# Four of the ten V additions beside block B's masks become TensorE products with diagonals

## The chip, the cores and the metric

The kernel runs on one core of a Trainium2 chip. A time is the device time of that core in microseconds (us). Four compute engines work beside each other: PE (TensorE, with its weight load PEld), DVE (VectorE), ACT (ScalarE) and POOL (GpSimd); SP (SyncE) issues plain DMAs, POOL also issues the gathering ones. Every engine works through its own instructions in order and waits on semaphores.

## The reference, cut to what matters

256 tokens of width 2048 go through two layers. Each layer ends in a PEER expert mixer: every token picks 128 of 16384 experts (8 heads x 16), each with a row of U and a row of V.

```python
def block_fn(args):              # 128 tokens at a time: block A, block B
    xb, eb, gb = args
    u = u_tab[eb]
    h = jnp.einsum("thkd,td->thk", u, xb)
    coef = gb * jax.nn.gelu(h, approximate=False)
    return jnp.einsum("thk,thkd->td", coef, v_tab[eb])
x = layer_norm(ALPHA * x + peer(...), ...)
```

## The kernel before, in words

The 256 tokens are two blocks of 128, `tb` = 0 (A) and 1 (B), one token to a partition. In each layer's mixer U rows are gathered and dotted first. Then the sum over V is split by columns:

- The upper half of the columns (1024 to 2047) is done densely. For each block a matrix of coefficients over all 16384 experts is built (`mix[0]`, `mix[1]`), and then PE multiplies all of V's upper halves with it (`weigh`, L924). SP streams these halves in pieces of 512 KB through four buffers (`all_v`).
- The lower half is gathered. For each of the 128 slots of each block (256 in all, `TILES`) POOL gathers a tile of 128 half rows, one to a token (4 KB each), into one of six ring tiles (`add_tile`, `G_RING` = 6), and DVE adds it, times the coefficient of its token, to a sum in PSUM (`add`, L1651). The even tiles belong to block A, the odd ones to block B. The last twelve (`TAIL`) come after the dense part; of these PE adds six with diagonals that ACT makes (L1256, L941).

The matrix of block B is built in 16 rounds (`ROUNDS`) of four sets (`SETS`) of two tokens. DVE makes the masks of a set (`mask_round`, L1671, one instruction for a set), for which it waits until PE has used the set of the round before; ACT (sets 0 and 1, L1234) or POOL (sets 2 and 3, L610) weighs it with the coefficients; PE multiplies (`mix_round`, L856: two products of 128x128 for a set); ACT copies each pair of sets to `mix[1]` (`take_round`, L1157). Round 0's masks are made ahead of the loop, while PE still sets up the sum's banks with ALPHA * x (`residual`, L718: four products of 128x512, after which it signals `x_scaled`).

DVE's order in this stage is written out by hand: masks of round 0, wait for `x_scaled`, add 0, masks of round 1, add 1, and so on up to add 9 (`FIRST_ADDS` = 10), then rounds 10 to 15 with masks alone, and after them the rest of the additions. POOL's order is: gathers 0 to 5, and in each of the rounds 0 to 9 the weighing of two sets and one gather (L597), which waits until the addition that held its ring tile is done (`g_used`). After the last round PE does `residual` for the upper half and begins the dense stream.

One matrix product of f32 stands in the trace as two MATMUL records: the four products of `residual` are eight records of L718.

Of the kernel before, what the change touches and what calls it, by code (L numbers as in the profile page):

```python
# [23 lines left out]
ACT = mybir.ActivationFunctionType  # L24
AX_X = mybir.AxisListType.X

P = 128
# [5 lines left out]
G_RING = 6  # L33
# [2 lines left out]
SETS = 4  # L36
PAIR = 2
FIRST_ADDS = 10
TAIL = 12
OPEN_GATHERS = 24  # L40
DOUBLE = 2
# [14 lines left out]
def build(nc, x, conv_w_in, conv_b_in, conv_w_dw, conv_b_dw, conv_ln_g, conv_ln_b, conv_w_out, conv_b_out,  # L56
          attn_w_kv, attn_w_q, attn_w_o, peer_w_q, peer_sub_keys, peer_u, peer_v, ln_g, ln_b, out):
    _, S, D = x.shape
    KC = D // P
    TB = S // P  # L60
    W = conv_w_dw.shape[1]
# [9 lines left out]
    HALF = D // 2  # L71
    TILES = TB * SLOTS
    ADDS = TILES - TAIL // TB
    BATCHES = P // BATCH
    ROUNDS = P // (SETS * PAIR)
    LOOP_ADDS = (TILES - TAIL) // G_RING // 2 * 2 * G_RING
    V_COPIES = (LOOP_ADDS - OPEN_GATHERS) // G_RING
# [11 lines left out]
    Q = D // 512  # L89
# [18 lines left out]
    with ExitStack() as ctx:  # L108
        def sb(name, shape, dt=F32):
            return ctx.enter_context(nc.sbuf_tensor(name, shape, dt))  # L110

        def sem(name):
            return ctx.enter_context(nc.semaphore(name))

        ps = ctx.enter_context(nc.psum_tensor("ps", [P, 8, 512], F32))
# [9 lines left out]
        ident = sb("ident", [P, P])  # L125
# [5 lines left out]
        NB_IN = 2 * KC  # L131
        vec_at = nc.sbuf_base
        vec = sb("vec", [P, NB_IN + 3 * KC])
        taps = sb("taps", [P, W * KC])
        stats = sb("stats", [P, TB, Q, 6])
        mv = sb("mv", [P, TB, 2])
        lnv = sb("lnv", [P, TB, 3])
# [5 lines left out]
        coef = sb("coef", [P, TB, SLOTS])  # L143
# [81 lines left out]
        g_row = [sem(f"g_row{i}") for i in range(G_RING)]  # L225
        v_all = [sem(f"v_all{i}") for i in range(D_RING)]
        v_last = [sem(f"v_last{i}") for i in range(2)]
        vec_t, vec_taken = sem("vec_t"), sem("vec_taken")
# [27 lines left out]
        g_used, d_used = sem("g_used"), sem("d_used")  # L256
        tail_row = [sem(f"tail_row{i}") for i in range(TAIL)]
        tail_diag, tail_sum = sem("tail_diag"), sem("tail_sum")
        dense_stats = sem("dense_stats")
        gelu_done, coef_done = sem("gelu_done"), sem("coef_done")  # L260
        slot_ready, slot_taken = sem("slot_ready"), sem("slot_taken")
        hot_made, hot_ready = sem("hot_made"), sem("hot_ready")
# [5 lines left out]
        x_scaled, dense_sum = sem("x_scaled"), sem("dense_sum")  # L268
# [65 lines left out]
        def add_tile(k):  # L334

            if k < 4:
                return work[:, 16384 + k * HALF:16384 + (k + 1) * HALF]
            return more_add[:, k - 4, :]
# [17 lines left out]
        def tail_weight(j):  # L356

            return work[:, TAIL * HALF + j // TB * P:TAIL * HALF + (j // TB + 1) * P]

# [24 lines left out]
        def _(sp):  # L384
# [84 lines left out]
            sp.wait_ge(d_used, D_RING + NKEY)  # L469
            sp.wait_ge(tail_row[TAIL - 5], 16)  # L470
            for p in range(PANELS):
# [23 lines left out]
        def _(pool):  # L495
# [30 lines left out]
            for layer in range(LAYERS):  # L526
# [67 lines left out]
                def gather_add(n):  # L594

                    pool.wait_ge(g_used, layer * ADDS + n + 1)
                    pool.indirect_dma_start(  # L597
# [8 lines left out]
                for r in range(ROUNDS):  # L606
                    for m in range(SETS // 2, SETS):
# [4 lines left out]
                                           op=ALU.mult).then_inc(set_weighed_pool, 1)  # L612
                    if r < FIRST_ADDS:
                        gather_add(G_RING + r)
                for n in range(G_RING + FIRST_ADDS, OPEN_GATHERS):
                    gather_add(n)
# [13 lines left out]
                with pool.Fori(opened // 2, LOOP_ADDS // (2 * G_RING)) as i:  # L630
                    for half in range(2):
                        gather_adds(half, bass.ds(i * (2 * per) + half * per, per), per, i * 2 + (copied + half + 1),
                                    i * (2 * G_RING) + (layer * ADDS + half * G_RING + 1))
                for n in range(LOOP_ADDS, TILES - TAIL):
                    gather_add(n)
# [13 lines left out]
        def _(pe):  # L649
# [109 lines left out]
            for r in range(4):  # L759
                mm = pe.transpose(ps[:, 7, r * RT:(r + 1) * RT], taps_raw[0:RT, r, :], ident[0:RT, 0:RT])  # L760
# [8 lines left out]
            for k in range(PILOT):  # L769
                mm = pe.matmul(ps[:, 7, 0:S], pilot_ones, conv[:, k, :], start=(k == 0), stop=(k == PILOT - 1))  # L770
# [7 lines left out]
            for n in range(KC):  # L778
# [4 lines left out]
                mm = pe.matmul(ps[:, 7, 0:S], mean_ones, conv[:, n, :], start=(n == 0), stop=(n == KC - 1), skip_group_check=True)  # L783
# [3 lines left out]
                mm = pe.matmul(ps[:, 6, 0:S], mean_ones, squares[:, n, :], start=(n == 0), stop=(n == KC - 1), skip_group_check=True)  # L787
# [9 lines left out]
            def peer(layer):  # L797
                turn_x(1 + 2 * layer)
                pe.wait_ge(sk_loaded, 16 * (layer + 1))
                for j in range(HC // 4):  # L800
                    pe.wait_ge(x_split, 16 * layer + j + 1)
                    for c in range(4):
                        mm = pe.transpose(ps[:, j, c * P:(c + 1) * P], sk_raw[:, 4 * j + c, :], ident[:, :])
# [3 lines left out]
                with pe.Fori(0, PANELS // RING) as i:  # L807
                    for s in range(RING):
# [5 lines left out]
                        for m in range(2):  # L814
                            j = 2 * s + m
                            pe.wait_ge(chunk_taken, i * 8 + (8 + 48 * layer + j + 1))
                            for tb in range(TB):
                                mm = pe.matmul(ps[:, j, S + tb * P:S + (tb + 1) * P], q_now[:, j, tb * P:(tb + 1) * P],
                                               sk_t[:, bass.ds(i * 8 + j, 1), :].rearrange("p a b -> p (a b)"),
                                               start=True, stop=True)  # L820
# [87 lines left out]
                for tb in range(TB):  # L908
                    for q in range(Q // 2):
                        mm = residual(tb, q)  # L910
                    mm.then_inc(x_scaled, 1)
                with pe.Fori(0, ROUNDS) as i:
                    mix_round(i)

# [18 lines left out]
                for k in range(D_RING):  # L933
                    pe.wait_ge(v_last[k % 2], (2 * layer + k // 2 + 1) * 16)
                    mm = weigh(full * D_RING + k, last_v[:, k % 2, :]).then_inc(d_used, 1)
                pe.wait_ge(g_used, G_RING + layer * ADDS + TILES - TAIL)
                for j in range(0, TAIL, TB):
                    pe.wait_ge(tail_diag, layer * (TAIL // TB) + j // TB + 1)
                    pe.wait_ge(tail_row[j], (layer + 1) * 16)
                    for q in range(Q // 2):  # L940
                        mm = pe.matmul(ps[:, q, :], tail_weight(j), tail_tile(j)[:, q * 512:(q + 1) * 512],  # L941
                                       start=False, stop=True, skip_group_check=True)
# [10 lines left out]
            for t in range(-2, HEADS + 3):  # L953
# [18 lines left out]
                if 0 <= t - 3:  # L972
# [3 lines left out]
                    if h >= 2:  # L976
                        pe.wait_ge(o_split, h - 1)
                    pe.matmul(ps[:, b, 0:S], v_tok[:, 0, h * P:(h + 1) * P], att[:, h % 5, 0:S],
                              start=True, stop=False, skip_group_check=True)
                    pe.matmul(ps[:, b, P:S], v_tok[:, 1, h * P:(h + 1) * P], att[:, h % 5, S:AW],  # L980
                              start=False, stop=True, skip_group_check=True).then_inc(o_ready, 1)
                if 0 <= t - 1 < HEADS:
# [3 lines left out]
                    if h >= 2:  # L986
# [4 lines left out]
                              skip_group_check=True).then_inc(rest_ready, 1)  # L991
# [9 lines left out]
        def _(act):  # L1001
# [35 lines left out]
            act.wait_ge(vec_t, 1)  # L1037
            act.activation(vec[:, :], ps[:, 6, 0:NB_IN + 3 * KC], ACT.Copy).then_inc(vec_taken, 1)
            act.wait_ge(vec_t, 2)
            act.activation(taps[:, :], ps[:, 7, 0:W * KC], ACT.Copy).then_inc(vec_taken, 1)  # L1040
            act.wait_ge(vec_taken, 2)


# [59 lines left out]
            def peer(layer):  # L1103
# [39 lines left out]
                def take_coef(tb):  # L1143

                    act.wait_ge(slot_ready, layer * TB + tb + 1)
                    act.activation(by_slot[:, tb, 2, :], ps[:, coef_bank(tb), 0:P], ACT.Copy).then_inc(slot_taken, 1)
# [78 lines left out]

                gelu_of(1)
                take_coef(1)
                act.wait_ge(slot_taken, layer * TB + 2)

                def weigh_set(i, m):  # L1230
# [36 lines left out]
            for u in range(U_K + 2, U_Q + 2):  # L1267
                round_half(u)
                c = u - 2
# [43 lines left out]
        def _(dve):  # L1313
# [12 lines left out]
                    dve.scalar_tensor_tensor(out=x_tok[:, tb, cols], in0=x_tok[:, tb, cols], scalar=ALPHA,  # L1326
                                             in1=bias_row[:, cols], op0=ALU.mult, op1=ALU.add).then_inc(x_biased, 1)
            dve.wait_ge(vec_taken, 2)
            taps_by = taps[:, :].rearrange("p (w c) -> p w c", c=KC)

            def column(at):
                return vec[:, bass.ds(at, 1)] if not isinstance(at, int) else vec[:, at:at + 1]
# [57 lines left out]
            for q in range(2):  # L1390
                c = conv[:, 4 * q:4 * q + 4, :]
# [191 lines left out]
            def peer(layer):  # L1583
# [63 lines left out]
                def add(landed_in, tile, tb, n, slot):  # L1647

                    dve.wait_ge(landed_in, n[0])
                    dve.wait_ge(g_used, n[1])  # L1650
                    dve.scalar_tensor_tensor(out=add_sum(tb), in0=tile, scalar=coef[:, tb, slot], in1=add_sum(tb),  # L1651
                                             op0=ALU.mult, op1=ALU.add).then_inc(g_used, 1)
# [12 lines left out]
                def mask_round(r):  # L1665

                    for m in range(SETS):
                        n = r * SETS + m
                        t = n * PAIR
                        dve.wait_ge(set_used, layer * ROUNDS * SETS + n + 1)  # L1670
                        dve.tensor_tensor(out=hot_set[:, m, :, :, :], in0=ps[:, 7, 0:P].unsqueeze(1).unsqueeze(1).to_broadcast([P, 2, PAIR, P]),  # L1671
                                          in1=by_slot[:, 1, 0:2, t:t + PAIR].unsqueeze(3).to_broadcast([P, 2, PAIR, P]),
                                          op=ALU.is_equal).then_inc(set_made, 1)
# [54 lines left out]
                dve.wait_ge(iota_copied, layer + 1)  # L1728
                mask_round(0)

                uses = [-(-(TILES - TAIL - k) // G_RING) for k in range(G_RING)]

                def ring_add(n):

                    k = n % G_RING
                    add(g_row[k], add_tile(k), n % TB, ((layer * uses[k] + n // G_RING + 1) * 16, G_RING + layer * ADDS + n - 1),
                        slice(n // TB, n // TB + 1))

                for n in range(ROUNDS):
                    if n:  # L1740
                        mask_round(n)
                    else:
                        dve.wait_ge(x_scaled, (layer + 1) * TB)
                    if n < FIRST_ADDS:
                        ring_add(n)
                turns = (TILES - TAIL - FIRST_ADDS) // G_RING - 1
                with dve.Fori(0, turns) as i:
                    for m in range(G_RING):
                        n = FIRST_ADDS + m
                        k = n % G_RING  # L1750
                        add(g_row[k], add_tile(k), n % TB,
                            (i * 16 + (layer * uses[k] + n // G_RING + 1) * 16, i * G_RING + (G_RING + layer * ADDS + n - 1)),
                            bass.ds(i * (G_RING // TB) + n // TB, 1))
                for n in range(FIRST_ADDS + turns * G_RING, TILES - TAIL):
                    ring_add(n)
# [4 lines left out]
                for j in range(1, TAIL, TB):  # L1760
                    n = TILES - TAIL + j
# [78 lines left out]
```

## Time and profile before

| what | value |
|---|---|
| median of 3 runs | 3434.25 us (3427.1 to 3434.84) |
| the profiled execution, its own time | 3431.66 us |
| its span, first to last instruction | 3429.1 us |
| PE busy | 2907.3 us (85%) |
| DVE busy | 2493.9 us (73%) |
| ACT busy | 816.9 us (24%) |
| POOL busy | 1625.5 us (47%) |
| mean granted clock of PE | 0.937 |

The profiled execution lies 2.6 us below the median, and 2.6 us of it lie outside the span. A share of busy time is a mean over stages with different limits; the stage of the change is 1122 to 1181 us in layer 0 and 2872 to 2930 us in layer 1, and the dense stage follows each.

### The profile page before, as it was taken

The numbers are of one execution on the slowest core, as the hardware profiler recorded it, in microseconds if no ns is written. First come the engines' busy times: TensorE is split into PE (matmuls) and PEld (weight loads), VectorE is DVE, ScalarE is ACT, GpSimd is POOL, SyncE is SP. The second block draws the span as 40 slices with busy tenths as digits, with TensorE's granted clock in tenths as the row PEclk, the third lists the DMA queues.
The fourth block names the chain that finished last, engine by engine and source line by source line (L and its number), as shares of the span: only waits on it lengthen the run. The fifth ranks groups of instructions, "written<-read, shape, count | busy, mean of one in ns | idle before, by whom it ended". The sixth has DMA issues, their size and how long they took to land.

```text
span 3429.1 us, 46010 instructions
## 1 busy us (share of the span) xinstructions
PE 2907.3 (85%) x15235; PEld 2233.8 (65%) x15235; DVE 2493.9 (73%) x3594; ACT 816.9 (24%) x1236; POOL 1625.5 (47%) x1373
## 2 busy tenths in 40 slices
PE   8999886667777799999799998967767777999995
PEld 7887876667777544444598977866667776444442
DVE  6995699787888866666643645888878888766666
ACT  1015322223433400000233533321224334100000
POOL 0000576776766544444300002867776775544443
PEclk9999998888989999999899999988888899999998
DMA  7434369999999599999754434499999997899998
GB/s 249 147 123 172 123 262 422 422 422 418 408 421 422 180 410 409 408 409 410 257 204 166 146 136 142 159 417 422 422 421 392 422 422 284 322 410 406 409 409 320
DMA packets 293886, 1108.01 MB, mean 323 GB/s; under 512 B 21972, under 2 KB 120852, under 8 KB 220692
## 3 DMA queue, kind: packets, MB, share of 16 engines
q0 software_dynamic: 147456, 805.37, 58.0%
q1 hardware_dynamic: 146324, 301.26, 24.4%
q8 instruction: 62, 1.02, 0.1%
q14 instruction: 44, 0.36, 0.0%
HBM read 1104.45 MB, written 2.10 MB: 323 GB/s over the span
## 4 chain that ended last, share of the span: by engine, by line
DMA 21%; PE 14%; DVE 7%; issue 5%; POOL 4%; ACT 1%; DVEq 0%; POOLq 0%; another core or an unknown queue 0%; ACTq 0%
DMA ring<-in_peer_u,index_now 10%; DMA more_add<-in_peer_v,index_add 8%; PE ps L679 7%; PE ps L701 5%; DVE ps L1651 2%; POOL ring L536 2%; DVE ring L1605 2%; DMA work<-in_peer_v,index_add 1%; POOL w_lo L520 1%; PE ps L881 1%; DVE hot_set L1671 1%; ACT w_hi L1028 1%; DVE ps L1469 0%; DMA work<-in_peer_v,index_v 0%; PE ps L718 0%
## 5 line engine op out<-in xcount | busy, mean ns | idle before, releaser
L536 POOL DMA_INDIRECT ring<-in_peer_u,index_now x508 | 862.4, 1698 | 360.6 <-DVE ring L1605 157.5
L1605 DVE SCALAR_TENSOR_TENSOR ring<-ring,x_tok 128x2048 f32<-128x2048 f32 x382 | 872.0, 2292 | 196.2 <-DMA ring<-in_peer_u,index_now 183.8
L924 PE MATMUL ps<-all_v,mix 128*128 128x512 f32 x1984 | 851.8, 592 | 0.0
L924 PEld LDWEIGHTS ps<-all_v,mix 128*128 128x128 f32 x1984 | 377.0, 190 | 474.5 <-issue 474.3
L1651 DVE SCALAR_TENSOR_TENSOR ps<-work,coef,ps 128x1024 f32<-128x1024 f32 x340 | 437.4, 1289 | 240.9 <-DMA work<-in_peer_v,index_add 219.5
L520 POOL TENSOR_TENSOR w_lo<-ring,w_hi 128x512 fp32r<-128x512 f32 x136 | 179.3, 1354 | 851.6 <-ACT w_hi L1028 833.2
L887 PE MATMUL ps<-x_dot,work 128*128 128x128 f32 x4096 | 515.8, 287 | 73.2 <-ACT work L1182 42.2
L887 PEld LDWEIGHTS ps<-x_dot,work 128*128 128x128 f32 x4096 | 494.3, 201 | 101.1 <-ACT work L1182 78.3
L881 PE MATMUL ps<-ident,ring 128*128 128x128 f32 x2016 | 310.2, 320 | 171.3 <-DMA ring<-in_peer_u,index_now 166.5
L626 POOL DMA_INDIRECT work<-in_peer_v,index_add x288 | 272.1, 945 | 297.4 <-DVE ps L1651 224.1
L1182 ACT ACTIVATE work<-ps 128x1024 f32<-128x1024 f32 x256 | 253.2, 1024 | 659.4 <-PE ps L881 652.9
L881 PEld LDWEIGHTS ps<-ident,ring 128*128 128x128 f32 x2016 | 283.8, 168 | 185.4 <-issue 100.8
L1399 DVE TENSOR_TENSOR w_lo<-ring,w_hi 128x2048 fp32r<-128x2048 f32 x78 | 178.8, 2293 | 255.1 <-ACT w_hi L1028 255.1
L679 PE MATMUL ps<-x_hi,w_hi 128*128 128x256 f32 x1024 | 296.3, 289 | 19.8 <-POOL w_lo L520 13.1
L679 PE MATMUL ps<-x_hi,w_lo 128*128 128x256 f32 x1024 | 292.2, 285 | 0.0
L679 PE MATMUL ps<-x_lo,w_hi 128*128 128x256 f32 x1024 | 292.2, 285 | 0.0
L1651 DVE SCALAR_TENSOR_TENSOR ps<-more_add,coef,ps 128x1024 f32<-128x1024 f32 x160 | 205.8, 1289 | 108.0 <-DMA more_add<-in_peer_v,index_add 98.9
L1028 ACT ACTIVATE w_hi<-ring 128x2048 fp32r<-128x2048 f32 x112 | 214.0, 1913 | 222.8 <-PE ps L701 157.8
L742 PE MATMUL ps<-x_chan,ring 128*128 128x256 f32 x1024 | 221.6, 379 | 0.8 <-ACT x_chan L1012 0.8
L1256 ACT ACTIVATE work<-ident,coef 128x128 f32<-128x128 f32 x12 | 3.7, 390 | 907.0 <-issue 453.6
L626 POOL DMA_INDIRECT more_add<-in_peer_v,index_add x144 | 135.1, 938 | 168.8 <-DVE ps L1651 130.8
L679 PEld LDWEIGHTS ps<-x_hi,w_hi 128*128 128x128 f32 x1024 | 199.1, 194 | 23.7 <-issue 18.7
(193 smaller groups left out, 3419.1 us busy)
## 6 DMA issues: line engine op xcount, KB each, us to landing
all_v<-in_peer_v SPq DMA_DIRECT2D x248, 512.0 KB
ring<-in_conv_w_in SPq DMA_DIRECT2D x16, 2048.0 KB, 8.8
ring<-in_peer_w_q SPq DMA_DIRECT2D x16, 2048.0 KB, 9.1
ring<-in_attn_w_kv SPq DMA_DIRECT2D x16, 2048.0 KB, 8.9
ring<-in_conv_w_out SPq DMA_DIRECT2D x8, 2048.0 KB, 7.7
ring<-in_attn_w_q SPq DMA_DIRECT2D x8, 2048.0 KB, 8.3
ring<-in_attn_w_o SPq DMA_DIRECT2D x8, 2048.0 KB, 7.6
ring<-in_peer_u,index_now POOLq DMA_INDIRECT x508
```

The source lines that it names most:

```text
L520: last = pool.tensor_tensor(out=half_as(w_lo, u)[:, part] if whole else half_as(w_lo, u)[:, part[1], :], in0=raw_half(u)[:, part] if whole ...
L536: pool.indirect_dma_start(tile, None, u_tab, bass.IndirectOffsetOnAxis(ap=index_now[:, half, s:s + 1], axis=0)).then_inc(landed_in, 16)
L626: pool.indirect_dma_start(add_tile(k), None, v_tab, bass.IndirectOffsetOnAxis(ap=index_add[:, half, k % TB, k // TB:k // TB + 1], axis=0)) ...
L679: mm = pe.matmul(ps[:, j, 0:S], w, xx, start=(k == 0 and t == 0), stop=(k == KC - 1 and t == 2))
L742: mm = pe.matmul(ps[:, bank, kind * S:(kind + 1) * S], panel_chan(panel_now)[:, k, (bank % 2) * P:(bank % 2 + 1) * P], x_chan[:, k, :], st ...
L881: mm = pe.transpose(turned_banks(h)[:, c, :], (first_tile if opening else u_tile)(s)[:, k * P:(k + 1) * P], ident[:, :])
L887: mm = pe.matmul(ps[:, 2 + e, 0:P], u_chan[:, h, c, :], x_dot[:, h * (KC // 2) + c, :], start=(h == 0 and c == 0), stop=(h == 1 and c == K ...
L924: mm = pe.matmul(ps[:, dense_bank(tb, q), :], mix[tb][:, row, :], tile[:, q * 512 - HALF:(q + 1) * 512 - HALF], start=False, stop=True, sk ...
L1028: act.activation(half_as(w_hi, u), raw_half(u), ACT.Copy).then_inc(w_rounded, 1)
L1182: act.activation(u_chan[:, h, :, :], turned_banks(h), ACT.Copy).then_inc(u_taken, 1)
L1605: dve.scalar_tensor_tensor(out=tile, in0=tile, scalar=1.0, in1=x_tok[:, tb, :], op0=ALU.mult, op1=ALU.mult, accum_out=coef[:, tb, slot]).t ...
L1651: dve.scalar_tensor_tensor(out=add_sum(tb), in0=tile, scalar=coef[:, tb, slot], in1=add_sum(tb), op0=ALU.mult, op1=ALU.add).then_inc(g_use ...
```

## The change

PE takes over additions 0 to 3 in each layer. ACT makes four diagonals of 128x128 from the identity, scaled by the coefficients of the slot, after it has taken block B's coefficients. PE, after `residual` and ahead of round 0 of `mix_round`, waits for each diagonal and each gathered tile and multiplies them into the same banks: two products of 128x512 for a tile. DVE no longer waits for `x_scaled`; its additions beside the masks are 4 to 9. The diagonals lie in the room of the convolution's taps, which grows from 496 to 512 columns.

```diff
+PE_ADDS = 4
+    TILE_USES = [-(-(TILES - TAIL - k) // G_RING) for k in range(G_RING)]
-        taps = sb("taps", [P, W * KC])
+        taps_room = sb("taps_room", [P, PE_ADDS * P])
+        taps = taps_room[:, 0:W * KC]
+        add_diag = taps_room[:, :].rearrange("p (n c) -> p n c", c=P)
+        diag_made = sem("diag_made")
@@ tensor
                     mm.then_inc(x_scaled, 1)
+                for n in range(PE_ADDS):
+                    pe.wait_ge(diag_made, layer * PE_ADDS + n + 1)
+                    pe.wait_ge(g_row[n], (layer * TILE_USES[n] + 1) * 16)
+                    for q in range(Q // 2):
+                        mm = pe.matmul(ps[:, Q * (n % TB) + q, :], add_diag[:, n, :], add_tile(n)[:, q * 512:(q + 1) * 512],
+                                       start=False, stop=True, skip_group_check=True)
+                    mm.then_inc(g_used, 1)
                 with pe.Fori(0, ROUNDS) as i:
                     mix_round(i)
@@ scalar
                 take_coef(1)
+                act.wait_ge(coef_done, (layer + 1) * TB)
+                for n in range(PE_ADDS):
+                    act.activation(add_diag[:, n, :], ident[:, :], ACT.Copy,
+                                   scale=coef[:, n % TB, n // TB:n // TB + 1]).then_inc(diag_made, 1)
                 act.wait_ge(slot_taken, layer * TB + 2)
@@ vector
                 mask_round(0)
-                for n in range(ROUNDS):
-                    if n:
-                        mask_round(n)
-                    else:
-                        dve.wait_ge(x_scaled, (layer + 1) * TB)
-                    if n < FIRST_ADDS:
+                for n in range(1, ROUNDS):
+                    mask_round(n)
+                    if PE_ADDS <= n < FIRST_ADDS:
                         ring_add(n)
```

## Rows read from the trace of the kernel before

**Rows 1.** The page's chain that ended last: share of the span by engine

```profile
DMA 21%; PE 14%; DVE 7%; issue 5%; POOL 4%; ACT 1%; DVEq 0%; POOLq 0%; another core or an unknown queue 0%; ACTq 0%
```

**Rows 2.** The chain through layer 1's stage: start us, us, what

```profile
2873.02 3.45 PE ps L718 x8
2876.49 1.29 DVE ps L1651
2877.78 2.39 DVE hot_set L1671 x4
...
2942.32 1.95 issue
```

**Rows 3.** Stage windows: busy us (records) of each engine, clock, DMA share, GB/s

```profile
2872.00:2878.00 6.00, 5.28 (x25) 3.40 (x25) 4.19 (x7) 2.41 (x7) 4.14 (x6) 1.00 0.80 257
...
1128.07:1165.20 37.13, 24.30 (x172) 20.54 (x171) 36.63 (x52) 23.64 (x60) 21.84 (x30) 1.00 0.51 151
1165.20:1180.90 15.70, 11.56 (x82) 9.68 (x82) 13.45 (x21) 11.23 (x30) 6.05 (x10) 1.00 0.03 12
```

**Rows 4.** Stage window of 100 us of layer 1's dense stage

```profile
2940.00:3040.00 100.00, 100.00 (x234) 44.27 (x233) 62.85 (x50) 0.00 (x0) 47.81 (x58) 1.00 1.03 409
```

**Rows 5.** PE's timeline: start us, us, instruction, count, idle before and its releaser

```profile
1122.81 0.41 PE L835 MATMUL ps<-ident,coef 128*128 128x128 f32 x1 [2.29 <-DVE coef L1645]
1123.02 5.22 PE L718 MATMUL ps<-x_tok,alpha_ident 128*128 128x512 f32 x8
1128.07 1.95 PE L856 MATMUL ps<-hot_set 128*128 128x128 f32 x16
...
1185.89 14.33 PE L924 MATMUL ps<-all_v,mix 128*128 128x512 f32 x33
```

```profile
2872.86 3.60 PE L718 MATMUL ps<-x_tok,alpha_ident 128*128 128x512 f32 x8
2876.29 1.95 PE L856 MATMUL ps<-hot_set 128*128 128x128 f32 x16
```

**Rows 6.** ACT's timeline in layer 0

```profile
1123.64 1.28 ACT L1234 ACTIVATE hot_set<-hot_set,by_slot 128x128 f32<-128x128 f32 x4
1129.16 0.60 ACT L1157 ACTIVATE mix<-ps 128x512 f32<-128x512 f32 x1 [4.23 <-PE ps L856]
...
1132.97 0.60 ACT L1157 ACTIVATE mix<-ps 128x512 f32 x1 [0.89 <-PE ps L856]
...
1165.20 0.60 ACT L1157 ACTIVATE mix<-ps 128x512 f32 x1 [0.89 <-PE ps L856]
...
1168.34 0.60 ACT L1157 ACTIVATE mix<-ps 128x512 f32 x1 [0.89 <-PE ps L856]
1168.84 0.69 ACT L1234 ACTIVATE hot_set<-hot_set,by_slot 128x128 f32<-128x128 f32 x2
```

**Rows 7.** DVE's timeline in layer 0

```profile
1129.47 2.48 DVE L1671 TENSOR_TENSOR hot_set<-ps,by_slot 128x512 f32<-128x512 f32 x4
1131.86 1.28 DVE L1651 SCALAR_TENSOR_TENSOR ps<-work,coef,ps 128x1024 f32<-128x1024 f32 x1
...
1165.11 1.89 DVE L1671 TENSOR_TENSOR hot_set<-ps,by_slot 128x512 f32<-128x512 f32 x3 [0.30 <-PE ps L856]
1167.26 0.69 DVE L1671 TENSOR_TENSOR hot_set<-ps,by_slot 128x512 f32<-128x512 f32 x1 [0.26 <-PE ps L856]
```

**Rows 8.** POOL's timeline: gather 1, a round's weighing, the first gather after the masks

```profile
1104.67 1.90 POOL L597 DMA_INDIRECT work<-in_peer_v,index_v  x1 [0.30 <-issue]
...
1131.43 1.21 POOL L610 TENSOR_TENSOR hot_set<-hot_set,by_slot 128x256 f32<-128x256 f32 x2 [0.62 <-DVE hot_set L1671]
...
1181.03 0.98 POOL L597 DMA_INDIRECT more_add<-in_peer_v,index_v  x1 [0.78 <-DVE ps L1651]
```

**Rows 9.** End of layer 1's dense stage: ACT after PE's last record, POOL's first tail gather

```profile
3383.92 1.87 ACT L1256 ACTIVATE work<-ident,coef 128x128 f32<-128x128 f32 x6 [453.39 <-PE ps L924]
...
3389.30 0.94 POOL L639 DMA_INDIRECT work<-in_peer_v,index_v  x1 [0.30 <-issue]
```

More of the change, by code:

```diff
@@ L1039, in _ @@
             act.wait_ge(vec_t, 2)
-            act.activation(taps[:, :], ps[:, 7, 0:W * KC], ACT.Copy).then_inc(vec_taken, 1)
+            act.activation(taps, ps[:, 7, 0:W * KC], ACT.Copy).then_inc(vec_taken, 1)
             act.wait_ge(vec_taken, 2)
@@ L1328, in _ @@
             dve.wait_ge(vec_taken, 2)
-            taps_by = taps[:, :].rearrange("p (w c) -> p w c", c=KC)
+            taps_by = taps.rearrange("p (w c) -> p w c", c=KC)
             def column(at):
@@ L1729, in peer @@
                 mask_round(0)
-                uses = [-(-(TILES - TAIL - k) // G_RING) for k in range(G_RING)]
+                uses = TILE_USES
                 def ring_add(n):
                     k = n % G_RING
-                    add(g_row[k], add_tile(k), n % TB, ((layer * uses[k] + n // G_RING + 1) * 16, G_RING + layer * ADDS + n - 1),
+                    add(g_row[k], add_tile(k), n % TB, ((layer * uses[k] + n // G_RING + 1) * 16, G_RING + layer * ADDS + (n if n == PE_ADDS else n - 1)),
                         slice(n // TB, n // TB + 1))
-                for n in range(ROUNDS):
-                    if n:
-                        mask_round(n)
-                    else:
-                        dve.wait_ge(x_scaled, (layer + 1) * TB)
-                    if n < FIRST_ADDS:
+                for n in range(1, ROUNDS):
+                    mask_round(n)
+                    if PE_ADDS <= n < FIRST_ADDS:
                         ring_add(n)
```

## The prediction

> **What bounds the kernel now.** I read the chain that ended last first: by share it is mostly DMA and PE, and little DVE [rows 1]. That says which engines carry the kernel, not what four additions are worth, so I followed the chain into the stage of the change [rows 2]. There it runs through PE's residual products, DVE's first addition, then masks, addition, masks, addition. So PE is what the stage waits for until round 0, and DVE after that.
>
> The windows say the same of the stage's two parts [rows 3]. In rounds 0 to 10 (1128.07 to 1165.20) DVE is busy 36.63 of 37.13 us: it is the bound. In the rounds without an addition it is busy 13.45 of 15.70 us, and DMA moves almost nothing (12 GB/s). There the bound is the loop ACT, PE, ACT: a copy of the mix waits 0.89 us for PE, which waits for ACT's weighing.
>
> The timelines give the pace. I take ACT's copy of sets 0 and 1 as a round's mark [rows 6]. Rounds 0 to 1: 1132.97 - 1129.16 = 3.81 us. 1 to 10: (1165.20 - 1132.97) / 9 = 3.58 us each. 10 to 11: 3.14 us. Together 36.04 us from mark 0 to mark 10. A round with an addition on DVE is thus only 0.44 us longer than one without, although the addition takes DVE 3.58 - 2.39 = 1.19 us (four masks take 1131.86 - 1129.47 = 2.39 us) [rows 7]. The rest of it fills DVE's idle time.
>
> After the stage, PE is busy 100 of 100 us and DMA moves 409 GB/s, against 151 beside the masks [rows 3, 4]. What starts that stage late ends it late.
>
> **The change, part by part.**
>
> *The products on PE.* Four tiles by two products of 128x512 in f32 are eight products, twice the four of residual. Those take 2876.29 - 2872.86 = 3.43 us at full clock, round 0 following without a gap [rows 5]. Eight take 6.86 us. In layer 0 residual took 5.05 us, because the clock was at its lower level after PE had idled 2.29 us; but the window from its end on shows 1.00 [rows 3, 5], so the new products, which come after it, are costed at full clock there too. PE is in order, and `mix_round` stands behind them. Round 0's sets are weighed before PE has done the products, and followed residual at once until now, so nothing else fills these 6.86 us: round 0 starts that much later. Queued behind it: DVE's masks of round 1, which wait for round 0's sets to be used; ACT's copies; POOL's second weighing. None of them has other work.
>
> I weigh a rule of the Trainium skill here. The trace shows 0.43 us for each of two records of a 128x512 f32 product [rows 5]. "TensorE: Matmul & The Clock Gate", section Back-to-back issue gap, gives 2.5 ns and a 2.4 GHz cycle per column, 216 ns at 512 columns; eight of those would be 1.7 us, and the change would save 0.7 us per layer. "FP8 and Floating Point Precision", section TensorE Precision Notes, says that true f32 takes four passes; four times 216 ns is 0.86 us, which agrees with the row, so the row's price stands.
>
> *Waits of the products.* The diagonals: ACT does four activations of 128x128 in 1.28 us [rows 6]. The four new ones start where L1234 did (1123.64) and are done at 1124.9, before residual ends at 1128.07; L1234's four then end at 1126.2, also before it. Cost nothing; the cover is residual and the products themselves. The tiles: gathers 0 and 1 were issued by 1106.6, 21 us before the products [rows 8]. Of gathers 2 to 5 the six microseconds from 2872 to 2878 moved 257 GB/s x 6 us = 1.54 MB [rows 3], nearly three tiles of 0.52 MB. PE wants tile 2 at 2876.29 + 3.43 = 2879.7 and tile 3 at 2881.4. Both are there. Cost nothing, or at worst a fraction of a microsecond.
>
> *What DVE gives up.* Additions 0 to 3 go. Rounds 0 to 4 then pass at the pace without addition, 3.14 us. Additions 4 to 9 stand in rounds 4 to 9. The first of them finds slack: DVE's mask of the next set 0 is complete at 1167.26 + 0.69 = 1167.95, ACT wants it at 1168.84 [rows 6, 7], so 0.89 us are free, and an addition ahead of it makes it 1165.11 + 1.80 + 1.19 - 1167.26 = 0.84 us late. The five after it cost 0.44 each. Mark 0 to mark 10 is then 10 x 3.14 + 5 x 0.44 = 33.6 us against 36.04: a gain of 2.4 us. In it is the wait for `x_scaled`, which was part of the 3.81.
> Bounds. Least gain: the first interval stays 3.81 and all six additions cost 0.44: 36.04 - (3.81 + 3 x 3.14 + 6 x 3.58) = 1.3 us. Most: in rounds 1 to 3 DVE's own pace of four masks (2.39 us, [rows 7]) would show in place of 3.14: 2.4 + 3 x 0.75 = 4.7 us. I take 2.4, since rounds 10 to 15 show 3.14 as ACT's pace and ACT has the same work in rounds 1 to 3.
>
> *POOL.* A round's weighing (1.21) and gather issue (0.98, and 0.3 of issue) fit in 3.14 [rows 8]. In round 0 its gather finds tile 0 freed by PE after 1.7 us of products. Rounds keep their one gather each, so sixteen gathers are in before the dense stage, as now: no bytes move from the dense stage into the idle one. Cost nothing.
>
> *After the stage.* Rounds 10 to 15 are as before. Both streams of the dense stage hang on the stage's end: PE's dense products follow the last round (1185.89, [rows 5]), and gather 16 waits for addition 10, which DVE does after its last masks (1181.03, [rows 8]). At the end POOL's first tail gather comes at 3389.30, 5.4 us after PE's last dense record [rows 9]. So a delay of PE's stream alone would be absorbed; but the gathers are late by the same, and they end last. I pass the delay on in full.
>
> **The sum.** Per layer +6.86 - 2.4 = +4.4 us; two layers +8.9 us. Against the profiled execution: 3431.66 + 8.9 = 3440.5 us. Against the median, 2.6 us higher: 3443.1. The runs of before spread over 7.7 us, so I put the level between the two: 3442 us, about 0.26% over before. From the bounds (gain 4.7 or 1.3) the two layers give +4.3 to +11.1 us, with the level's spread about 3435 to 3449 us.
>
> **The rivals.**
>
> *The products run at the lower clock, or wait for tiles.* PE now idles 2.29 us ahead of residual in layer 0 and falls to 0.5 [rows 5]. Did the low level last through the products in both layers, they would take 13.7 us each in place of 6.86: +22.6 us in all, 3455. For it: layer 0 shows the level fall right there. Against: residual's records are dense, and the window behind it shows 1.00 [rows 3]. It decides from a clock below 1.00 in the 6.9 us after residual. The Trainium skill ("TensorE: Matmul & The Clock Gate", section What's actually happening) says that the throttled state is the default and activity releases it, at which the trace agrees with its 1.00 after residual.
>
> *The products cost almost nothing.* If PE did them in a fraction of the rows' time or the dense stage took the delay up in its 5.4 us of slack [rows 9], what remains lies between -4.9 us (all gain, no cost) and +4: 3430 to 3438. Against: PE shows no gap to put them in between residual and round 0.
>
> *Faster.* Stalls called issue, in which an engine waits for nothing the profile shows, stand in the chain, 1.95 us at 2942.32 among them [rows 2]; 5% of the span is of this kind [rows 1]. The change shortens DVE's program and lengthens PE's, which could shift them. To come out over 0.3% faster it must take away 8.9 + 10.3 = 19.2 us, ten such stalls of 1.95 us: 3424. Nothing in the profile says that they would go rather than move; as many could come.
>
> *Slower by such stalls.* The same mechanism the other way, with three or more new stalls: 3448 and more.
>
> **How the numbers follow.** About 0.3% (10.3 us) is what a measurement of this kernel can tell from no change. Chances: the forecast 0.64 (of which about three tenths lie over +10.3 us); lower clock or late tiles 0.08; products absorbed 0.15; faster by stalls 0.05; slower by stalls 0.08. Slower by over 0.3%: 0.64 x 0.3 + 0.08 + 0.08 = 0.35, and I add 0.02 for a higher level of the run. Within 0.3%: 0.64 x 0.7 + 0.13 = 0.58. Faster: 0.05. The range from 3433 to 3454 leaves out the faster case, the lowest part of the absorbed one and the full price of the lower clock.
>
> **What the profile after would show.** Sixteen new PE records of 128x512 ahead of round 0, 6.9 us from first to last, clock 1.00. Round 0 of L856 6.9 us after residual's end. ACT's marks at 3.14 us in rounds 0 to 4 or 5, then 3.58 up to 10, then 3.14. DVE idle from round 0's masks to round 0 on PE, with no addition between. The last masks, the first L924 and the first tail gather each about 4.4 us later, measured from residual's end. The prediction is wrong if the products overlap with round 0, if rounds 1 to 3 go faster than 3.14, if the clock falls, or if the dense stage ends when it did in spite of a late start.

## The result and the profile after

| | runs | median | lowest to highest |
|---|---|---|---|
| before | 20 | 3429.18 us | 3426.06 to 3435.45 |
| after | 20 | 3437.07 us | 3434.01 to 3442.24 |

The ratio is 1.0026, with a 95% interval of 1.0020 to 1.0032: the change costs 8.9 us (6.9 to 11.0). The two medians differ by 7.9 us; the ratio is not their quotient, and differences below are taken from such ratios. The sum had said 8.9. The level was off instead: seventeen more runs of before brought its median from 3434.25 to 3429.18, and 3442 was built on the old one.

The profiled execution after took 10.6 us more between first and last instruction (3439.7 against 3429.1). Of the 10.6 us, 7.3 lie in the two stages of the change (before had the lower clock in one of them) and 2.6 in the dense parts, as the table below has it; the profiled run itself, with 3441.63 us, lies 4.6 us over its kernel's median. PE is busy 17.3 us more, DVE 7.9 us less. The page's head, and its line of engines:

```profile
span 3439.7 us, 46074 instructions
PE 2924.6 (85%) x15267; PEld 2242.9 (65%) x15267; DVE 2486.0 (72%) x3586; ACT 817.1 (24%) x1244; POOL 1622.7 (47%) x1373
```

PE's timeline after, layer 0 (start us, us, instruction, count, idle before and releaser), answering to [rows 5]:

```profile
1123.26 0.30 PE L840 MATMUL ps<-ident,coef 128*128 128x128 f32 x1 [2.37 <-DVE coef L1661]
1123.40 3.60 PE L723 MATMUL ps<-x_tok,alpha_ident 128*128 128x512 f32 x8
1126.83 7.03 PE L921 MATMUL ps<-work,taps_room 128*128 128x512 f32 x16
1133.70 1.95 PE L861 MATMUL ps<-hot_set 128*128 128x128 f32 x16
...
1189.15 11.32 PE L936 MATMUL ps<-all_v,mix 128*128 128x512 f32 x26
```

The sixteen new records (L921) stand between residual and round 0 and take 1133.70 - 1126.83 = 6.87 us. There is no idle time before them, so neither a diagonal nor a tile was late. Round 0 to the dense stream is 55.45 us; it was 57.82 (1185.89 - 1128.07, [rows 5]). From residual's end to the dense stream it is 62.32 us against 57.82: 4.5 us more. Layer 1 has the same three figures: 6.86, 55.46 and 62.32 us. The first tail gather comes 4.2 us later after residual's end in layer 1 (517.25 us against 513.01) and 6.7 us later in layer 0 (517.44 against 510.75), where 4.4 was expected.

The windows of both layers' products (busy us of each engine, clock, DMA share, GB/s) show what they cost the others. DVE and ACT do nothing in them:

```profile
1126.83:1133.70 6.87, 6.87 (x17) 3.04 (x16) 0.00 (x0) 0.00 (x0) 1.78 (x3) 1.00 0.69 245
...
2883.03:2889.89 6.86, 6.86 (x17) 3.04 (x16) 0.00 (x0) 0.00 (x0) 1.76 (x3) 1.00 0.74 251
```

ACT's timeline after, answering to [rows 6]: the four diagonals (L1242), the weighing behind them, then the marks of rounds 0, 1, 3, 4, 5, 6, 10 and 11:

```profile
1123.77 1.27 ACT L1242 ACTIVATE taps_room<-ident,coef 128x128 f32<-128x128 f32 x4
1124.94 1.27 ACT L1250 ACTIVATE hot_set<-hot_set,by_slot 128x128 f32<-128x128 f32 x4
1134.79 0.60 ACT L1169 ACTIVATE mix<-ps 128x512 f32<-128x512 f32 x1 [8.58 <-PE ps L861]
...
1137.92 0.60 ACT L1169 ACTIVATE mix<-ps 128x512 f32 x1 [0.89 <-PE ps L861]
...
1144.19 0.60 ACT L1169 ACTIVATE mix<-ps 128x512 f32 x1 [0.89 <-PE ps L861]
...
1147.33 0.60 ACT L1169 ACTIVATE mix<-ps 128x512 f32 x1 [0.89 <-PE ps L861]
...
1150.57 0.60 ACT L1169 ACTIVATE mix<-ps 128x512 f32 x1 [0.89 <-PE ps L861]
...
1154.16 0.60 ACT L1169 ACTIVATE mix<-ps 128x512 f32 x1 [0.89 <-PE ps L861]
...
1168.49 0.60 ACT L1169 ACTIVATE mix<-ps 128x512 f32 x1 [0.89 <-PE ps L861]
...
1171.63 0.60 ACT L1169 ACTIVATE mix<-ps 128x512 f32 x1 [0.89 <-PE ps L861]
```

The diagonals and the weighing behind them are done at 1126.2, before residual ends at 1126.83. The marks: 0 to 1 in 3.13 us, 3 to 4 in 3.14, 4 to 5 in 3.24, 5 to 6 in 3.59, 10 to 11 in 3.14. Mark 0 to mark 10 is 33.70 us; the prediction had 33.6, before it was 36.04. In DVE's timeline the first addition beside the masks comes at 1145.90, after 8.84 us of idle time ahead of round 1's masks:

```profile
1123.03 2.48 DVE L1687 TENSOR_TENSOR hot_set<-ps,by_slot 128x512 f32<-128x512 f32 x4
1134.35 3.19 DVE L1687 TENSOR_TENSOR hot_set<-ps,by_slot 128x512 f32<-128x512 f32 x5 [8.84 <-PE ps L861]
...
1145.90 1.28 DVE L1667 SCALAR_TENSOR_TENSOR ps<-more_add,coef,ps 128x1024 f32<-128x1024 f32 x1
```

For the comparisons below I read the same marks from each kernel's timelines. "Stage" runs from the turn of block B's coefficients (the single 128x128 product ahead of residual) to the first dense record. It holds residual, whose four products take 3.43 us at full clock; an asterisk marks a stage in which part of residual ran at the lower clock, for up to 1.7 us more. "Dense" is from its first record to the first normalised row of the mixer. Times in us, layer 0 / layer 1, then what the timed runs gave.

| kernel | round 0 to dense | stage | dense | ratio to before (interval) |
|---|---|---|---|---|
| before | 57.82 / 57.82 | 63.08* / 61.39 | 479.06 / 482.19 | |
| after | 55.45 / 55.46 | 65.89 / 65.90 | 482.26 / 481.61 | 1.0026 (1.0020 to 1.0032) |
| no products | 55.54 / 55.53 | 61.32 / 61.66 | 482.36 / 482.76 | 0.9996 (0.9987 to 1.0005) |
| no products, no tile wait | 55.43 / 55.44 | 59.01 / 60.65* | 482.99 / 482.45 | 0.9985 (0.9976 to 0.9994) |
| before, residual three times | 57.78 / 57.78 | 69.92* / 69.92* | 482.43 / 480.24 | 1.0039 (1.0026 to 1.0053) |
| two additions on PE | 56.34 / 56.34 | 65.04* / 63.34 | 482.55 / 481.58 | 1.0009 (1.0000 to 1.0018) |
| five additions on PE | 54.99 / 54.99 | 68.66* / 68.84* | 482.50 / 480.88 | 1.0033 (1.0021 to 1.0045) |
| products spread | 62.10 / 62.10 | 67.37* / 65.67 | 481.89 / 480.24 | 1.0018 (1.0009 to 1.0027) |
| spread, later gather | 57.54 / 57.54 | 62.81* / 61.11 | 480.11 / 480.79 | 0.9994 (0.9985 to 1.0003) |
| before, late products | 64.65 / 64.64 | 69.91* / 69.91* | 478.01 / 483.92 | 1.0034 (1.0025 to 1.0043) |
| before, early residual | 58.05 / 58.05 | 59.91 / 59.90 | 481.12 / 483.40 | 0.9987 (0.9978 to 0.9996) |
| before, sixteen additions | 60.04 / 60.04 | 63.62 / 63.61 | 475.63 / 475.82 | 0.9981 (0.9972 to 0.9990) |
| early residual, sixteen additions | 60.25 / 60.36 | 62.11 / 62.22 | 476.81 / 476.30 | 0.9966 (0.9954 to 0.9978) |
| the change on top of that | 57.69 / 57.69 | 66.41 / 66.41 | 476.52 / 476.48 | 0.9996 (0.9987 to 1.0005) |

"Dense" varies by some 3 us without an edit that touches it, and so do the parts before the stage: one profile settles the stage's tenths, not the total's.

### The profile page after: what moved, and what is told of

Its sections match the earlier page's. It is cut to its first block, busy times and chain, and to the rows that moved or that the text cites. A ratio compares the mean times of both kernels' runs of the same rounds, so it can differ in the third digit from the quotient of the medians.

```text
span 3439.7 us, 46074 instructions
## 1 busy us (share of the span) xinstructions
PE 2924.6 (85%) x15267; PEld 2242.9 (65%) x15267; DVE 2486.0 (72%) x3586; ACT 817.1 (24%) x1244; POOL 1622.7 (47%) x1373
## 4 chain that ended last, share of the span: by engine, by line
DMA 20%; PE 15%; DVE 6%; issue 5%; POOL 4%; ACT 1%; POOLq 0%; DVEq 0%; ACTq 0%
DMA ring<-in_peer_u,index_now 10%; PE ps L684 7%; DMA more_add<-in_peer_v,index_add 6%; PE ps L706 5%; DMA work<-in_peer_v,index_add 3%; DVE ps L1667 2%; POOL ring L541 2%; DVE ring L1621 2%; POOL w_lo L525 1%; PE ps L886 1%; ACT w_hi L1040 1%; DVE hot_set L1687 0%; DVE ps L1485 0%; DMA work<-in_peer_v,index_v 0%; PE ps L849 0%
## 5 line engine op out<-in xcount | busy, mean ns | idle before, releaser
L1667 DVE SCALAR_TENSOR_TENSOR ps<-work,coef,ps 128x1024 f32<-128x1024 f32 x332 | 426.9, 1289 | 235.8 <-DMA work<-in_peer_v,index_add 220.9
```

## The experiments

### The load on PE by itself

The kernel before, with residual's four products done three times:

```diff
+                for again in range(3):
                     for tb in range(TB):
                         for q in range(Q // 2):
                             mm = residual(tb, q)
+                        if again == 2:
                             mm.then_inc(x_scaled, 1)
```

> The kernel before with nothing of the change but its load on PE: the four residual products of the lower half are done three times instead of once, eight more products of 128x512 ahead of round 0, with the same result. My theory: 6.86 us more per layer and nothing back, +13.7 us (ratio 1.0040). Rival 1, the cost is in the other edits: 0 to +2 us. Rival 2, the dense stage absorbs up to 5.4 us per layer: +3 us.

3442.65 against 3428.93 us, ratio 1.0039: +13.4 us, with an interval of 8.9 to 18.2. No edit of the change is in it, only eight products at its place. In the profile the stage is 69.92 - 61.39 = 8.53 us longer than the full-clock stage of before; 6.86 of it are products and the rest is the lower clock, which this profile has in both layers at the start of residual. Both rivals lie outside the interval.

### The change without its products

```diff
-                    for q in range(Q // 2):
-                        mm = pe.matmul(ps[:, Q * (n % TB) + q, :], add_diag[:, n, :], ...)
-                    mm.then_inc(g_used, 1)
+                    pe.sem_inc(g_used, 1)
```

> The changed kernel with its eight products per layer left out: PE still waits for each diagonal and tile and signals, but the first four tiles' contributions are missing from the sum. My theory: the products cost 6.86 us per layer and the shorter work of VectorE gives back 2.4, all of it passed on to the end, so this kernel comes out 13.7 us below the changed one and 4.9 us below the one before (ratio 0.9986). Rival 1, the cost is in the other edits (diagonals, waits, the shifted rooms, the order of additions): it stays 5 to 9 us above before. Rival 2, the dense stage absorbs gains and losses of the stage ahead of it: within 2 us of before.

3427.69 against 3428.93 us, ratio 0.9996: -1.4 us, from -4.5 to +1.7. My figure of -4.9 lies just outside, and the second rival had it right. But not for its reason: the stage itself had not become shorter (61.32 and 61.66 us). The chain of this kernel in layer 1 shows why (start us, us, what):

```profile
2875.82 0.94 POOL work L602
2876.75 0.30 issue
2877.06 5.92 DMA work<-in_peer_v,index_v
2882.97 0.46 issue
2883.43 0.72 PE ps L861 x4
```

Tile 3, issued at 2877.06, is there for PE 5.92 us later. Residual was over at 2877.44 + 3.43 = 2880.87, so PE waited 2.56 us, and 2.2 us in layer 0. In the changed kernel the products of tiles 0 to 2 cover that wait. Taken away, they uncovered it, and it ate the 2.4 us that DVE gives back. So I took the wait out too. POOL waits for the four tiles instead, before it gathers over them:

```diff
-                    pe.wait_ge(g_row[n], (layer * TILE_USES[n] + 1) * 16)
@@ gpsimd, in gather_add(n), after the wait for g_used
+                    if G_RING <= n < G_RING + PE_ADDS:
+                        pool.wait_ge(g_row[n - G_RING], (layer * TILE_USES[n - G_RING] + 1) * 16)
```

> The changed kernel without its eight products per layer and without PE's wait for the four tiles (POOL waits for them instead, rounds later, before it gathers over them); the first four tiles' contributions are missing from the sum. In the run without products that kept the wait, PE stood 2.2 to 2.6 us per layer ahead of round 0 until tile 3 had landed. My theory: that wait took the place of the gain; without it round 0 follows residual at once, the dense stream starts 2.4 us earlier per layer than before, -4.8 us in all (ratio 0.9986). Rival, the dense stage absorbs what the stage ahead of it gains: -2 to +1 us.

3424.97 against 3429.40 us, ratio 0.9985: -5.1 us, from -8.2 to -2.1. The stage at full clock is 59.01 us against 61.39, 2.38 less. The gain of DVE's relief is real and reaches the end of the kernel: the interval ends just short of the rival's -2.

### Two and five additions on PE

`PE_ADDS` = 2 and 5.

> The change with two additions on PE instead of four. My theory: products 3.43 us per layer, marks 0 to 10 take 10 x 3.14 + 7 x 0.44 = 34.5 us in place of 36.04, so +1.9 us per layer and +3.8 us in all. Rival 1, a fixed cost of the other edits: 7 to 9 us as with four.

> The change with five additions on PE instead of four. My theory: products 8.6 us per layer, marks 0 to 10 take 10 x 3.14 + 4 x 0.44 = 33.2 us, so +5.7 us per layer and +11.5 us in all. Rival 1, a fixed cost of the other edits: 7 to 9 us as with four.

Two: 1.0009, +3.1 us (0 to 6.2). Five: 1.0033, +11.3 us (7.2 to 15.4). With four at +8.9 the series rises with the number of products; a fixed cost of 7 to 9 us is excluded by the first run. Round 0 to dense is 56.34, 55.46 and 54.99 us for two, four and five: 0.44 to 0.47 us for each addition off DVE, while each costs 1.72 us on PE.

### The products between the rounds

Two products after each of the rounds 0 to 3:

```diff
                 for n in range(PE_ADDS):
+                    mix_round(n)
                     pe.wait_ge(diag_made, layer * PE_ADDS + n + 1)
...
-                with pe.Fori(0, ROUNDS) as i:
+                with pe.Fori(PE_ADDS, ROUNDS) as i:
```

> The changed kernel with its products spread: two after each of the rounds 0 to 3 instead of eight ahead of round 0, same result. PE idles 0.54 us between rounds without an addition. My theory: each pair costs 1.72 - 0.54 = 1.2 us, 4.7 us per layer in place of 6.86, against a gain of 2.4: +2.3 us per layer, +4.6 us over before, 4.3 below the changed kernel. Rival, the products cost by their number wherever they stand: +8.9 us as the changed kernel. Rival, they hide in PE's idle time altogether: -4.9 us.

1.0018, +6.2 us (3.1 to 9.3), which holds both my 4.6 and the rival's 8.9. The stage decides: spreading saved next to nothing, since round 0 to dense is 62.10 us, 6.64 more than the 55.46 of the changed kernel, whose 6.86 us of products stand ahead of round 0. The timelines of PE and POOL in layer 1 show a loop:

```profile
2887.09 1.88 PE L922 MATMUL ps<-work,taps_room 128*128 128x512 f32 x4
2888.81 1.05 PE L861 MATMUL ps<-hot_set 128*128 128x128 f32 x8
2890.91 1.28 PE L861 MATMUL ps<-hot_set 128*128 128x128 f32 x8 [1.05 <-POOL hot_set L615]
2892.03 1.88 PE L922 MATMUL ps<-work,taps_room 128*128 128x512 f32 x4
```

```profile
2889.25 0.97 POOL L602 DMA_INDIRECT work<-in_peer_v,index_v  x1 [2.76 <-PE ps L922]
2890.24 1.18 POOL L615 TENSOR_TENSOR hot_set<-hot_set,by_slot 128x256 f32<-128x256 f32 x2
```

POOL's gather waits for the product, POOL's weighing of the next round stands behind the gather, and PE's sets 2 and 3 wait for that weighing: 2892.03 - 2887.09 = 4.94 us for a round. I moved the gathers one round back:

```diff
-                    if r < FIRST_ADDS:
-                        gather_add(G_RING + r)
+                    if 1 <= r <= FIRST_ADDS:
+                        gather_add(G_RING + r - 1)
```

> The changed kernel with its products spread, two after each of the rounds 0 to 3, as in the spread run, but POOL gathers into a freed tile one round later, so that its weighing of the next round no longer stands behind a product. In the spread run a round took 4.94 us in the loop product, gather, weighing, PE. My theory: with that loop gone a pair of products costs 1.72 - 0.54 = 1.2 us; round 0 to the dense stream 55.46 + 4.7 = 60.2 us in place of 62.1, and +4.6 us in all over before. Rival, PE's other waits fill the same gap and the products cost their full time: 62.1 us and +8.6.

0.9994, -2.1 us (-5.1 to +1.0): no difference that these runs can tell from before, and better than I expected. Round 0 to dense is 57.54 us, so the eight products cost 2.1 us and not 4.7; by the stage this kernel lies 0.3 us per layer under before (61.11 against 61.39). PE now runs without a gap through rounds 0 to 3:

```profile
2877.14 1.95 PE L861 MATMUL ps<-hot_set 128*128 128x128 f32 x16
2878.92 1.88 PE L922 MATMUL ps<-work,taps_room 128*128 128x512 f32 x4
2880.64 1.95 PE L861 MATMUL ps<-hot_set 128*128 128x128 f32 x16
```

A round is four sets (1.78 us) and a pair of products (1.72), 3.50 us, only 0.36 over the 3.14 of ACT's loop. I had counted only the one gap of 0.54 us ahead of a round; in all, PE does nothing for 3.14 - 1.78 = 1.36 us of a round without an addition, and the products use all of it.

### PE's dense stream late, the gathers not

The kernel before with residual of the upper half, ahead of the dense stream, three times:

```diff
                 pe.wait_ge(mix_taken, 2 + BATCHES * TB * (layer + 1))
+                for again in range(3):
                     for tb in range(TB):
                         for q in range(Q // 2, Q):
                             residual(tb, q)
```

> The kernel before with eight more products of 128x512 per layer on PE alone, placed after the last round and ahead of the dense stream (the residual of the upper half done three times, same result); the gathers start when they did. If the gather stream ends the dense stage and PE's dense stream has 5.4 us of slack: 6.86 - 5.4 = 1.5 us per layer, +3 us in all. If PE's dense stream sets the end together with it (the two share DMA, so later dense loads also press on the gathers): up to the full +13.7 us.

1.0034, +11.7 us (8.6 to 14.7): most of the 13.7, not the 3 that a slack of 5.4 us per layer would leave. In both layers PE now ends last, and POOL's first tail gather waits for PE's last dense record; before, it came 5.4 us after it in layer 1 [rows 9] and 3.0 us after it in layer 0 (1638.82 - 1635.86). POOL in layer 0, PE and POOL in layer 1:

```profile
1641.43 0.94 POOL L639 DMA_INDIRECT work<-in_peer_v,index_v  x1 [2.75 <-PE ps L925]
...
2942.46 17.64 PE L925 MATMUL ps<-all_v,mix 128*128 128x512 f32 x40
2964.69 78.78 PE L925 MATMUL ps<-all_v,mix 128*128 128x512 f32 x179 [4.59 <-DMA all_v<-in_peer_v]
...
3399.55 0.93 POOL L639 DMA_INDIRECT work<-in_peer_v,index_v  x1 [17.53 <-PE ps L925]
```

In layer 0 a part was absorbed: from the first dense record to that gather it is 1641.43 - 1190.94 = 450.49 us, against 452.93 before and 455.12 in the kernel after, so 2.4 to 4.6 of the 6.8 us were made up. In layer 1 PE's stream stalled for 4.59 us near its start, and the same stretch is 457.09 us against 455.19 before: nothing was made up. A reading that fits, argued and not tested: the two streams pull on one DMA; with PE late, the gathers have it to themselves, and after five pieces (40 records) PE finds the sixth not there yet. How the 11.7 us divide between slack, stall and chance one profile does not settle.

One more wait lies on PE's dense stream, in all fourteen kernels and both layers: ahead of its last two pieces PE waits 7.1 to 8.3 us for their load. PE and SP before, in layer 0:

```profile
1611.63 7.03 PE L924 MATMUL ps<-last_v,mix 128*128 128x512 f32 x16
1626.01 9.81 PE L924 MATMUL ps<-last_v,mix 128*128 128x512 f32 x16 [7.35 <-DMA last_v<-in_peer_v]
...
1615.25 3.76 SPq L465 DMA_DIRECT2D last_v<-in_peer_v  x2
```

In the program these loads (L465) go into the two buffers of the two pieces before, so SP issues them only when PE has used those. The first of the two is issued at 1615.25 and there for PE at 1626.01, 10.8 us later. Where PE ends last, as in this run and in the kernel with sixteen additions below, that wait stands in the chain. No experiment touches it.

### Two edits that the readings point to

Block A's half of residual goes ahead of the turn of block B's coefficients, where PE idled 2.29 us in layer 0 [rows 5]:

```diff
+                pe.wait_ge(mix_taken, 2 + layer * TB * BATCHES + BATCHES)
+                for q in range(Q // 2):
+                    mm = residual(0, q)
+                mm.then_inc(x_scaled, 1)
                 turn_coef(1)
-                for tb in range(TB):
-                    for q in range(Q // 2):
-                        mm = residual(tb, q)
-                    mm.then_inc(x_scaled, 1)
+                for q in range(Q // 2):
+                    mm = residual(1, q)
+                mm.then_inc(x_scaled, 1)
```

> The kernel before with block A's half of the residual (two products of 128x512, 1.72 us) moved ahead of the turn of block B's coefficients, into the 1.8 to 2.3 us in which PE idles there; same result. My theory (what stands on PE between the coefficients and round 0 is paid in full): round 0 1.5 to 1.7 us earlier in each layer, -3.2 us, and up to 1.6 us more where layer 0's clock would have fallen in that gap: -3 to -5 us. Rival, the gap is needed by the coefficients' chain or the dense stage absorbs it: 0.

0.9987, -4.5 us (-7.5 to -1.4). The stage is 59.91 and 59.90 us, 1.5 below the full-clock stage of before and 3.2 below the one with the lower clock: the expected -3 to -5 us.

`FIRST_ADDS` = 16:

> The kernel before with sixteen additions beside the masks instead of ten, so that six more gathers run in the stage in which DMA is nearly idle. If an addition costs 0.44 us of the stage: the dense stream starts 2.6 us later per layer. If the dense stage is bound by DMA and the gathers, six tiles of 0.52 MB are 7.7 us of its 409 GB/s, of which 5.4 can be had before PE's dense stream ends last: -2.8 us per layer, -5.6 us in all. If PE's dense stream alone sets the end: +5.2 us.

0.9981, -6.5 us (-9.6 to -3.4). The stage is 2.2 us longer (63.61 against 61.39), the dense part 6.4 us shorter (475.82 against 482.19, layer 1), and PE's dense stream ends last. POOL's timeline at the end of layer 1:

```profile
3378.63 0.94 POOL L597 DMA_INDIRECT work<-in_peer_v,index_v  x1 [0.35 <-DVE ps L1651]
3380.00 0.94 POOL L639 DMA_INDIRECT work<-in_peer_v,index_v  x1 [0.44 <-PE ps L924]
```

So a gather moved out of the dense stage is worth more than the 0.44 us that its addition costs beside the masks. Both edits together, and the change on top:

> The kernel before with both edits that came out faster: block A's residual ahead of the turn of block B's coefficients, and sixteen additions beside the masks. If they add up: -4.5 - 6.6 = -11 us (ratio 0.9968). If the early residual only shifts PE's dense stream, which ends last with sixteen additions, and the gathers were what the ten-addition kernel gained by: -7 us.

> The change (four additions on PE) on top of the kernel with the early residual and sixteen additions. My theory: the same 6.86 us of products less the same 2.4 us per layer, so 8.9 us over that kernel, -2 us against before. Rival, with VectorE loaded in all rounds its relief is worth more: up to -7 us against before.

Together 3416.69 against 3429.40 us, ratio 0.9966: -11.7 us (-15.8 to -7.5), as the sum of the two, -11.0, would have it. It is the fastest kernel of the study. The change on top of it gives 0.9996, -1.4 us (-4.5 to +1.7), so it costs 10 us there by the ratios (12.0 by the medians); by the stage 66.41 - 62.16 = 4.25 us per layer, 8.5 in all. The intervals of the two runs are too wide to tell these apart. The rival that DVE's relief is worth more when all rounds carry an addition is not borne out: round 0 to dense falls by 2.6 us, as against 2.4.

## Why the prediction was right

**The products, +6.86 us per layer.** Measured 6.87 and 6.86 in the profile, and 13.4 us in all where they alone were added. Full clock in both layers, as costed. The row of residual was the right price. The Trainium skill ("TensorE: Matmul & The Clock Gate", section Back-to-back issue gap), taken at its 216 ns for a product of 512 columns, would have made it 1.7 us, which the 6.87 us rule out.

**What DVE gives back, 2.4 us.** Measured 57.82 - 55.46 = 2.36 us in the profile, and in time -5.1 us for both layers once the products and the tile wait were gone. The finer steps hold too: the first of the six additions cost 0.10 us, the others 0.44.

**The diagonals, nothing.** Done before residual ended, as said. The room of the taps and the new semaphore show nowhere: without products and wait the kernel is as fast as the DVE gain alone makes it, within an interval of 6 us.

**The tiles, nothing.** True, but the prediction did not see what covered it. It argued from the bytes moved and took the tiles as there before 2879.7 and 2881.4. In the run without products tile 3 was there for PE 5.92 us after its issue, which is 2.2 to 2.6 us after residual's end; the products of the tiles before it were its cover. In the profile after, tile 3 is issued at 2879.17 and wanted at 2883.03 + 3 x 1.72 = 2888.2; 5.92 us from issue is 2885.1, so some 3 us were left (an estimate from these rows). That is why the run without products missed my figure for it.

**Passed on in full.** Right for this change, where PE and the gathers are late together: the dense part was 482.26 and 481.61 us after, within the scatter of the other kernels. The side remark fell: that a delay of PE's stream alone would be absorbed is refuted by +11.7 us where it should have been +3. The prediction had the 5.4 us between PE's end and the tail gather from layer 1 alone; in layer 0 they are 3.0, and 2.4 to 4.6 us were made up there. In layer 1 nothing was, with a stall of 4.59 us in PE's stream, whose cause stays open.

**The rivals.** The lower clock: in the profile after, residual ran at full clock in both layers, so this profile does not put the rival to the test. The kernel with five additions on PE does, since its residual ran partly at the lower level in both layers. Windows of residual and of the products behind it, layer 1:

```profile
2876.89:2882.03 5.14, 5.14 (x10) 2.12 (x10) 2.12 (x4) 2.90 (x10) 3.59 (x5) 0.67 0.90 307
2882.03:2890.61 8.58, 8.58 (x22) 3.80 (x20) 0.00 (x0) 0.00 (x0) 0.97 (x1) 1.00 0.38 123
```

The mean granted clock is 0.67 in residual and 1.00 in the ten products, so the low level did not last into the products here, as the prediction argued. Products at almost no cost: not where they stand; between the rounds, with the gathers moved back, they come to 2.1 us per layer. Stalls of issue: nothing here needs them.

**The level.** 3442 was 4.9 us over the measured median. It stands on 3433.1 us for before, which leaned on three runs whose median lay 5 us above that of twenty: 3.9 us of the miss. The rest is the 1.0 us between 8.9 and the difference of the medians. That sum and ratio agree to the tenth is luck; the interval is 4 us wide. The terms, which agree to 0.1 us in the profile, are not. With twenty runs of each the interval is only 0.12% wide, so this measurement tells a difference well below the 0.3% that the prediction took for the limit.

## What to carry to other kernels

Work moved to an engine with idle time is free only where that idle time is not its turn in the chain: ahead of a loop that all engines wait for, it cost its full length here (6.86 us), and between the rounds a third of it, once no gather waited for it. Price relief by the pace with and without the operation (0.44 us), not by the operation's own time (1.19 us). And when an experiment takes work out, ask which wait it had covered; when it moves work, ask what stands behind the new wait on an in-order queue.

## What the runs showed of the hardware

- The clock ahead of residual falls at one time and not at another, and nothing in these runs says when. In the eleven profiles that keep the whole residual behind the gap, PE idles 1.76 to 2.43 us there in each of the 22 stages. In 11 of them part of residual then ran at the lower level, for up to 1.7 us more; gaps of 2.35 to 2.4 us are found on both sides, and before has one stage of each kind [rows 5]. Its granted clock in layer 0, in which PE had idled 2.29 us, is 0.50 from 1123 to 1126 and 1.00 from 1127 on. In the three kernels with the early residual the gap is 0.61 to 0.66 us, and none of their six stages shows the lower level.
- A tile of 128 gathered half rows (0.52 MB), the second of four gathers issued in a row, was there for the waiting engine 5.92 us after its issue, though its bytes are 1.3 us of the 409 GB/s of the dense stage.
- A load of 512 KB that SP issued beside the gathers was there for PE 10.8 us after its issue (1615.25 to 1626.01, before, layer 0), though its bytes are 1.3 us of 409 GB/s. PE's wait for it is 7.1 to 8.3 us in all 28 dense stages.
